# The ones that keep TensorE busy at the start, split into three groups that follow the loads

### What is the reference?

```python
def rmsnorm(x, g):
    y = xf * lax.rsqrt(jnp.mean(xf * xf, axis=-1, keepdims=True) + EPS)
    return y * g

h = rmsnorm(x, g_mix[i])
proj = h @ w_in[i]          # q, k, v of attention and of the delta rule, gates
...
x = x + merged @ w_out[i]
x = x + (jax.nn.silu(gu[..., :D_FF]) * gu[..., D_FF:]) @ w_down[i]
ple_gate = jax.nn.sigmoid(rmsnorm(x, g_ple[i]) @ w_ple_gate[i])
x = x + ple_gate * (p[i] @ w_ple_proj[i])
return rmsnorm(x, g_final)
```

### What was edited?

The seven products of ones become ten, in three groups. Six are issued at once; three wait for weight block 0 to land, and one waits for `x` part 0 to land.

```diff
             pe.wait_ge(ones_made, 1)
             pe.wait_ge(row_made, 1)
-            for n in range(7):
-                mm(banks[3][0:SUB, 0:QUARTER], first_ones[:, :], spread_row[:, 0:2, :], start=True, stop=True)
+
+            def warm(times):
+                for n in range(times):
+                    mm(banks[3][0:SUB, 0:QUARTER], first_ones[:, :], spread_row[:, 0:2, :], start=True, stop=True)
+
+            warm(6)
+            pe.wait_ge(raw_loaded[0], 16)
+            warm(3)
+            pe.wait_ge(x_loaded[0], 16)
+            warm(1)
```

### What does the profiler show before the change?

The page is one execution under the profiler, slowest core; times in us unless marked ns, Lnnn a source line. Parts: engine busy times, 40 slices in busy tenths (PEclk is TensorE's granted clock), DMA queues, the critical chain, the costliest instruction groups (busy, mean ns, idle before and its releaser), DMA issues.

```text
span 451.4 us, 7542 instructions; the slowest of 8 cores (445.4 to 451.4 us)
## 1 busy us (share of the span) xinstructions
PE 422.6 (94%) x2885; PEld 364.4 (81%) x2885; DVE 335.2 (74%) x515; ACT 267.4 (59%) x463; POOL 23.1 (5%) x52
## 2 busy tenths in 40 slices
PE   5999999999999779999999899999989999999992
PEld 2769999999988579999999678877766788888771
DVE  2934987687898862356696698658988999899694
ACT  4933585983031334533222799785696986886695
POOL 1000100422000053000000000000000000000000
PEclk9799999999999959999999999999999999999997
DMA  7995481211114212131431899989999999999901
GB/s 199 327 268 168 81 203 48 70 37 36 47 51 154 76 57 87 48 141 48 152 105 48 258 309 333 347 293 356 293 327 304 294 327 346 341 299 341 366 28 46
DMA packets 24228, 86.45 MB, mean 192 GB/s; under 512 B 2784, under 2 KB 3072, under 8 KB 23808
## 3 DMA queue, kind: packets, MB, share of 16 engines
q1 hardware_dynamic: 21312, 76.38, 51.1%
q10 hardware_dynamic: 2096, 6.96, 5.0%
q0 software_dynamic: 784, 2.62, 3.1%
HBM read 84.89 MB, written 0.54 MB: 189 GB/s over the span
## 4 chain that ended last, share of the span: by engine, by line
PE 64%; DVE 21%; ACT 5%; DVEq 4%; issue 3%; DMA 2%; ACTq 1%; SPq 0%
PE acc L1667 15%; PE acc L1443 12%; PE six L1667 7%; PE six L1443 6%; PE six L1502 5%; DVE w L616 4%; PE acc L1432 3%; DVE kvb L1085 3%; PE acc L1439 3%; DVE wl L616 2%; DVE Y L1225 2%; DVE solved L1222 2%; DMA x_sb<-x_t 2%; PE six L1565 2%; PE six L1523 1%
## 5 line engine op out<-in xcount | busy, mean ns | idle before, releaser
L616 DVE TENSOR_TENSOR w<-raw,w 128x1024 fp32r<-128x1024 f32 x62 | 73.8, 1220 | 11.3 <-ACT w L612 8.2
L612 ACT ACTIVATE w<-raw 128x1024 fp32r<-128x1024 f32 x62 | 63.1, 1053 | 21.3 <-PE acc L1443 7.4
L616 DVE TENSOR_TENSOR wl<-raw,wl 128x1024 fp32r<-128x1024 f32 x54 | 63.3, 1218 | 2.7 <-ACT wl L612 2.5
L1443 PE MATMUL acc<-h_new,w 128*128 128x320 f32 x376 | 64.0, 320 | 0.0
L1443 PEld LDWEIGHTS acc<-h_new,w 128*128 128x128 f32 x376 | 58.0, 194 | 0.1
L612 ACT ACTIVATE wl<-raw 128x1024 fp32r<-128x1024 f32 x54 | 53.3, 1054 | 0.1
L1667 PE MATMUL acc<-wl,hT 128*128 128x512 f32 x204 | 49.4, 393 | 2.0 <-DVE wl L616 1.1
L1667 PEld LDWEIGHTS acc<-wl,hT 128*128 128x128 f32 x204 | 37.8, 188 | 11.2 <-issue 1.6
L759 ACT ACT_TABLE_LOAD x19 | 24.4, 1283 | 16.0 <-PE six L1555 6.1
L1085 DVE SCALAR_TENSOR_TENSOR kvb<-convin,params,kvb 128x1024 f32<-128x1024 f32 x24 | 30.8, 1285 | 1.8
L1443 PE MATMUL six<-h_new,w 128*128 128x320 f32 x184 | 29.6, 311 | 0.0
(11 more groups left out here) (256 smaller groups left out, 738.3 us busy)
## 6 DMA issues: line engine op xcount, KB each, us to landing
raw<-blocks SPq DMA_DIRECT2D x132, 512.0 KB, 9.9
x_sb<-x_t SPq DMA_DIRECT2D x8, 512.0 KB, 11.0
bias<-bias ACTq DMA_DIRECT2D x4, 640.0 KB, 7.6
aT_all<-masks ACTq DMA_DIRECT2D x1, 2048.0 KB, 15.8
aT_all<-gc_rows POOLq DMA_DIRECT2D x1, 2048.0 KB, 16.7
raw_own<-blocks SPq DMA_DIRECT2D x4, 512.0 KB, 4.3
gains<-gains ACTq DMA_DIRECT2D x1, 1536.0 KB, 13.1
Lc<-aT_all POOLq DMA_DIRECT2D x16, 32.0 KB, 2.0
```

Source lines behind the costliest of these rows:

```text
L612: nc.scalar.activation(w_part(n, 0), raw_block(n), ACT.Copy).then_inc(hi_made, 1)
L616: nc.vector.tensor_tensor(w_part(n, 1), raw_block(n), w_part(n, 0).bitcast(f32), ALU.subtract).then_inc(lo_made, 1)
L1443: last = mm(bank_of(j)[:, :job.width], w_part(n, a)[:, part * P:(part + 1) * P], h, start=(first and a + b == 0), stop=(end and a == 1))
```

### What were the times without the change?

| what | value |
|---|---|
| median of the timed runs | 453.83 us |
| the profiled execution's own time | 453.2 us |
| its span, the slowest core (core 1) | 451.4 us |
| TensorE busy | 422.6 us, 94% |
| VectorE busy | 335.2 us, 74% |
| ScalarE busy | 267.4 us, 59% |

### What was predicted before the run?

TensorE was taken to set the pace where the change acts: 3.0 us less 0.46 us gives core 1 about 2.6 us, not all kept, so 453.83 less 2.1, or 451.7 us, between 449.8 and 453.9 us.

### What happened to the run time?

The edit hardly moved the run time (-0.44%).

The changed kernel took 451.62 us (median of 21 runs), the kernel before beside it 453.71 us (21 runs). The ratio is 0.9956, with a 95% interval of 0.9941 to 0.9972, so it is faster by 0.44%. The profiled execution took 452.13 us. Runs that other causes slowed by several per cent are left out of every ratio.

What follows compares the result with a forecast made beforehand.

Steps and rivals of the forecast that it cites:

- the mechanism of the forecast: TensorE's 2.23 us gap before core 1's first real product brings half clock over the first slices; added ones fill it.
- two prices, 2.6 and 1.8 us: Net gain of about 2.6 us on core 1; 1.8 us if one core still falls to half clock.
- The half clock was priced at 3.0 us on core 1: Slices 0 and 1 at full clock take 2 x 2.59 instead of 8.24 us, some 3.0 us less.
- The delay by the added products: On core 1 the last product of ones ends at 10.2 us, 0.46 us behind the former start of real work.
- The early cores: Cores 0 and 3: ones end at 9.7 us against a start of 8.2; about 0.6 us lost, 5.7 to spare.
- The rival: Late cores keep a gap and half clock, three added products delay all by 0.5 us: 454.4 us; slower: 0.06.
- one late core would hold the gain back: Core 2, x landing at 10.2 us, keeps a 1 us gap and may fall again, holding the gain to 1.8 us.

Runs made afterwards that it cites:

- three variants of it with nine to twelve products: Changed kernel with all ten ones at once (0.9973), without the last one waiting for x part 0 (0.9977), or with five on weight block 0's landing (0.9963).
- the four variants that keep some ones: Against the changed kernel: ten at once (0.9973), nine without the last (0.9977), five on weight block 0's landing (0.9963), seven as three, three, one (0.9941).

### Why was the prediction right, and where its terms were off?

The forecast was 451.7 us, 2.1 us below the time before; the kernel took 451.62 us against 453.71 us beside it, a ratio of 0.9956 (0.9941 to 0.9972). The traces bear out the mechanism of the forecast, that ones placed later keep TensorE's clock up on cores whose data come late. That the two numbers agree to 0.1 us is in part luck: 2.1 us was a choice between two prices, 2.6 and 1.8 us, several terms behind them were off, and one loss was not in them.

Some words first. The ones are the products of ones that TensorE multiplies ahead of real work. A slice is one of the eight parts of the projection, and ScalarE's start on `x` is the moment at which the first load of `x` has landed. A core "fell" if its granted clock dropped to 0.50 for a part of the time from 7 to 22 us.

- **The main cause is the clock of TensorE over the first slice of the projection, and over the first two on the slowest core.** In the kernel before, the seven products of ones ended by 8.3 us, and on 8 of the 16 cores of two profiled executions the granted clock then fell to 0.50 for 3.4 or 6.8 us. In the changed kernel and in three variants of it with nine to twelve products, 2 of 32 cores fell. Earlier loads don't explain that: of the cores on which ScalarE began on `x` after 8.5 us, 7 of 8 fell before, and 2 of 17 in these four kernels. A core that keeps the clock starts slice 2 some 6.6 us after ScalarE begins on `x`; with 3.4 us at half clock it needs 7.7 to 8.1 us, with 6.8 us of it 8.9 us. TensorE is busy nearly without a break from there to 140 us, and the rest follows at a fixed distance: spans were the start of slice 2 plus 430.7 to 432.3 us on the cores of all eight profiles that had no more than the usual time at half clock in the middle of the kernel.
- **More ones are not needed for the gain; their place is enough.** The same seven products in groups of three, three and one took 451.01 us, ratio 0.9941 (0.9920 to 0.9961). Its trace shows one fall in eight cores, but also that on four cores the ones behind the landing still ran at half rate, so how it comes by its whole gain is not shown. Nor is it shown that more ones at the front would not do: ten at once gave 451.75 us, 0.9973 (0.9942 to 1.0004); its trace shows no fall, its time is not told apart from either kernel.
- **The half clock was priced at 3.0 us on core 1; it measured about 2.3 us.** The forecast set both slices at full clock to 2.59 us each. Slice 0 took 3.24 us (9.50 to 12.74 us): its first products are done sooner at full clock, but TensorE then stands idle for 0.31 and 0.30 us for ScalarE's and VectorE's next parts, and VectorE's low part is there 2.2 to 2.3 us after ScalarE's start on `x` in both kernels. From that start to slice 2 it was 8.93 us (8.98 to 17.91 us) before and 6.60 us (8.74 to 15.34 us) after.
- **The delay by the added products was priced at 0.46 us on core 1; it was nothing.** This step failed in its unit: one product of ones was taken as 5.08 / 7 = 0.73 us, an average over two rates. The first ones run at half rate, 0.91 us each; those behind weight block 0's landing ran at full rate, 0.49 us each (1.48 us for three on cores 4 and 6). The ones on core 1 ended at 9.4 us and not at 10.2 us, and the first real product came 0.76 us after ScalarE's start on `x`, as before. The two errors nearly cancel: 2.6 us net was forecast for this core, 2.3 us measured. The early cores were to lose 0.6 us; cores 0, 2 and 5 lost up to 0.4 us (6.8 to 7.0 us to slice 2). The rival, that the falls stay and the ones delay all by 0.5 us, adds up to 454.3 and not to the 454.4 us given.
- **That one late core would hold the gain back was right in the profiled execution; its size was not.** Core 6 got its `x` at 10.5 us, stood idle for 1.51 us ahead of the last product of ones, fell to half clock and set the time with 450.3 us; the other seven ended between 444.7 and 447.8 us. It left 1.1 us of gain in the slowest span (451.4 to 450.3 us), where 1.8 us was forecast; its `x` came 0.3 us later than the latest before. In the 18 executions that the comparison rests on, the slowest core had a mean granted clock of 0.985 or less 17 times, and such cores averaged 449.0 us against 446.7 us for the others. A fall at the start gives such a mean, but so does the loss of the next point, and without their traces the two are not told apart. The variant with two more products on the weight block's landing was to settle whether the late core's gap is the reason. No load came that late in its profile, so this stays open.
- **What the forecast did not have** is a second loss, on the slowest core too. In the middle of the kernel, at 158 to 170 us, some cores get more time at half clock than the others, and their spans are the start of slice 2 plus 433.3 to 434.0 us, some 2 us more. This met 11 of the 64 profiled cores, 8 of them without a fall at the start, and among the 11 the slowest of both executions of the kernel before. Core 1's span fell by 4.7 us and not by 2.6 us: 2.33 us by the clock at the start, 0.24 us by an earlier `x`, and 2.13 us because it escaped this loss. Two stretches of core 1 (busy time by engine, granted clock third from the end), before and then after:

```profile
163.00:164.00 1.00, 1.00 (x7) 1.00 (x6) 0.00 (x0) 0.31 (x1) 0.92 (x3) 0.50 0.98 389
169.00:170.00 1.00, 1.00 (x6) 0.67 (x6) 1.00 (x2) 0.00 (x0) 0.00 (x0) 0.50 0.83 307
```

```profile
163.00:164.00 1.00, 1.00 (x41) 0.96 (x30) 0.97 (x2) 0.56 (x2) 0.92 (x3) 1.00 0.00 0
169.00:170.00 1.00, 1.00 (x19) 0.93 (x19) 0.49 (x1) 0.00 (x0) 0.92 (x3) 1.00 0.97 283
```

The second loss shows in seven of the eight profiles, with few ones and with many, but on no core in that of the changed kernel; that the change touches it was neither shown nor ruled out. The profiled cores whose records show both, 6.8 us at half clock at the start and the loss in the middle, are core 1 of both executions of the kernel before, each with a mean granted clock of 0.976. A slowest core with 0.978 or less stood in 37 of the 56 executions of the kernel before that the ratios of the experiments rest on, in none of the 18 of the changed kernel, and in 2 of the 38 of the four variants that keep some ones. So the gain in the time goes with the end of such cores; which of the two losses each of them had is not on record.

The Trainium skill (TensorE: Matmul & The Clock Gate, "What's actually happening") says that "the default state is throttled, and activity releases the throttle", and that the watch on activity runs free of the kernel's start. The trace agrees with the first: ones begin at 0.91 us each and come to 0.49 us. No run here tests the second by itself; it would fit that of two cores of the same execution of the kernel before, one kept its clock over an idle time of 2.71 us and one lost it after 1.01 us.

### What carries over to other kernels?

Work that only keeps TensorE's clock up is worth what it does on the slowest core, and its place counts: seven products spread to the landings brought 0.6%, the same seven at the front brought no more than none at all (453.31 us without any). Tying such filler to the semaphores of the loads that are waited for lets it get later with them. That this beats a longer row at the front was not shown (451.75 us with ten at once), and it did not save the one core whose `x` came at 10.5 us. Where the metric is the slowest core, look at the clock and the start of each core, not at the one on the page.

### What did the runs show of the hardware?

- The recorded granted clock can be 1.00 at the start of a span although the first products run at half rate. Without any ones, core 1 shows 1.00 from 9.8 to 14 us, and its product of 384 columns took 0.66 us; with full rate the same product takes 0.41 us. A first stretch has to be read by the durations of its products.
- The length of an idle time alone doesn't tell whether the clock falls. In one execution of the kernel before, 2.71 us on core 4 left it at 1.00 and 1.01 us on core 6 was followed by 0.61 in the stretch from 9.8 to 14 us.
- At which moment TensorE's first products get faster differs between cores: ten products of ones in one row, begun at 2.44 us on each core, took 5.79 to 7.38 us.
- The first load of `x` gets to ScalarE at quite different times on the eight cores: 7.42 to 10.22 us in the first profile of the kernel before, 7.24 to 10.51 us in the changed kernel, and which core is late changes from run to run.
